# Last down projection: three units of seven block products, weights moving, and the residual turned by the matmul engine

## What was changed

The last down projection becomes three units: the 22 feature tiles are taken as 11 pairs, in groups of 4, 4 and 3 pairs. In a unit, the first and the second tile of each pair, and the two sequences (for g) or the two halves of the output columns (for w_down), make 2 x 2 blocks. Sums of blocks are formed on VectorE (the first on GpSimd), and seven products per unit give the four output blocks. Each product has 2 token tiles, 4 (or 3) tiles of features and 3 matmuls: 2 x 11 x 3 x 7 = 462 in all. Partial results are copied between PSUM banks by ScalarE to seed the next product, and added to the token tiles y_t after each unit. Operands are split for each product: ACT makes u_hi of a weight block of up to 128x2048 and one operand part of 128x1024, GpSimd and VectorE the rests. The residual is turned by 32 matmul-engine transposes against the identity, eight behind each of four products of units 1 and 2, and added by VectorE from PSUM. The final norm's order of work changes with it. Loads are blocks of 1 MB into six buffers.

```diff
+LAST = DEPTH - 1
+GROUPS_OF = ((0, 4), (4, 4), (8, 3))
+NU = len(GROUPS_OF)
+A11, A12, S2, S1, S3, S4, A22 = range(7)
+NP = 7
...
+    UA, UB, UC, UD = (0, 7), (1, 2), (4, 5), (3, 6)
+    U_BANKS = (UA, UA, UB, UD, UC, UB, UC)
+    Z12, Z13 = LAST * SZ + SZ - 2, LAST * SZ + SZ - 1
...
+        return (b11_at(u), b21_at(u), t2_at(u), b11_at(u), B12_AT, B22_AT, b21_at(u))[i]
+    def u_count(u, i, t=1):
+        return 2 * (NP * u + i) + t + 1
+    def sum_count(u, k):
+        return 4 * u + k
...
+                sp.wait_ge(s_add, 4 * Z12 + 4)
+                sp.wait_ge(s_lo, 4 * Z12 + 4)
+                load_block(0, 0, 0)
+                sp.wait_ge(block_done, 7 * Z12 + 6)
+                load_block(0, 0, 1)
+                sp.wait_ge(s_add, 4 * Z13 + 4)
+                sp.wait_ge(s_lo, 4 * Z13 + 4)
+                load_block(0, 1, 0)
+                load_block(0, 1, 1)
+                sp.wait_ge(block_done, 7 * Z13 + 6)
+                load_block(1, 0, 0)
+                reload()
...
+                def unit_lo(u, i):
+                    x, n = NP * u + i, GROUPS_OF[u][1]
+                    pool.wait_ge(u_hi_ok, x + 1)
+                    nc.gpsimd.tensor_tensor(u_lo[x % 2][:, 1:n, :], fw[w_at(u, i)][:, 1:n, :], f32(u_hi[x % 2][:, 1:n, :]),
+                                            ALU.subtract).then_inc(u_lo_pool, 1)
+                def rest(u, j):
+                    pool.wait_ge(o_hi_ok, NP * u + j + 1)
+                    if j == S1:
+                        pool.wait_ge(o_sum_ok, 4 * u + 2)
+                    nc.gpsimd.tensor_tensor(o_rest(u, j), o_source(u, j), f32(o_hi[j][:, 0:GROUPS_OF[u][1], :]), ALU.subtract)\
+                      .then_inc(o_lo_pool, 1)
...
+                unit_lo(0, 0)
+                pool.wait_ge(fw_in[B12_AT], 16)
+                pool.wait_ge(u_lo_vector, 1)
+                pool.wait_ge(u_lo_pool, 1)
+                nc.gpsimd.tensor_tensor(fw[0][:, :, :], fw[B12_AT][:, :, :], fw[0][:, :, :], ALU.subtract).then_inc(u_sum_ok, 1)
+                for x in range(NU * NP):
+                    u, i = x // NP, x % NP
+                    if x + 1 < NU * NP:
+                        unit_lo((x + 1) // NP, (x + 1) % NP)
+                    if i < 4:
+                        rest(u, (S1, S3, S4, A22)[i])
+                continue
             split(S_D)
...
+            def unit_hi(u, i):
+                x, n, f = NP * u + i, GROUPS_OF[u][1], w_at(u, i)
+                if i in (0, 1):
+                    sc.wait_ge(fw_in[f], b1_in(u))
+                elif i == 5:
+                    sc.wait_ge(fw_in[f], b2_in(u))
+                else:
+                    sc.wait_ge(u_sum_ok, sum_count(u, {2: 2, 3: 1, 4: 3, 6: 4}[i]))
+                if x < 2:
+                    sc.wait_ge(block_done, 7 * (Z12, Z13)[x] + 7)
+                else:
+                    sc.wait_ge(u_done, u_count(0, x - 2))
+                nc.scalar.activation(u_hi[x % 2][:, 0:n, :], fw[f][:, 0:n, :], ACT.Copy).then_inc(u_hi_ok, 1)
+            def operand(u, j):
+                t0, n = GROUPS_OF[u]
+                if u == 0:
+                    sc.wait_ge(block_done, 7 * Z13 + {A11: 1, A12: 2, S2: 3, S1: 7, S3: 4, S4: 5, A22: 6}[j])
+                else:
+                    sc.wait_ge(u_done, u_count(u - 1, j))
+                if j in (A11, A12, A22):
+                    sc.wait_ge(gated_ok, (l * FSLOT + t0 + n - 1) * 2 + 2)
+                else:
+                    sc.wait_ge(o_sum_ok, 4 * u + {S1: 1, S2: 2, S3: 3, S4: 4}[j])
+                nc.scalar.activation(o_hi[j][:, 0:n, :], o_source(u, j), ACT.Copy).then_inc(o_hi_ok, 1)
...
+            def first_seed(u, t):
+                sc.wait_ge(u_done, u_count(u, 0, t))
+                if u == 0:
+                    sc.wait_ge(conv2_ok, conv_n(l, SZ - 2, 1))
+                else:
+                    sc.wait_ge(c12_ok, 2 * (u - 1) + t + 1)
+                nc.scalar.activation(bank[UB[t]][:, :], bank[UA[t]][:, :], ACT.Copy).then_inc(u_seeded, 1)
...
+                    unit_hi(0, 0)
+                    for j in (A11, A12):
+                        operand(0, j)
                 seed(z, 2)
...
+                for x in range(NU * NP):
+                    u, i = x // NP, x % NP
+                    if i == 1:
+                        first_seed(u, 1)
+                    if i == 3:
+                        second_seed(u, 1)
+                    if x + 1 < NU * NP:
+                        unit_hi((x + 1) // NP, (x + 1) % NP)
+                    if x == 0:
+                        block_centre(SZ - 1, 0)
+                    if i == 0:
+                        first_seed(u, 0)
+                    if x == 0:
+                        block_centre(SZ - 1, 1)
+                        operand(0, S1)
+                        operand(0, S3)
+                    if i < 2:
+                        operand(u, (S4, A22)[i])
+                    elif u + 1 < NU:
+                        operand(u + 1, i - 2)
+                    if i == 2:
+                        second_seed(u, 0)
+                    first = {(0, 2): C11, (0, 5): C22, (0, 6): C12, (1, 0): C21}
+                    if (u, i) in first:
+                        for t in range(2):
+                            first_out(first[u, i], t)
...
+            def block_sum_of(u, k):
+                n = GROUPS_OF[u][1]
+                b11, b21, t2 = (fw[f][:, 0:n, :] for f in (b11_at(u), b21_at(u), t2_at(u)))
+                b22, b12 = fw[B22_AT][:, 0:n, :], fw[B12_AT][:, 0:n, :]
+                x = NP * u
+                if k == 1:
+                    ve.wait_ge(fw_in[B12_AT], b2_in(u))
+                    ve.wait_ge(u_lo_vector, x + 1)
+                    ve.wait_ge(u_lo_pool, x + 1)
+                    out, left, right = b11, b12, b11
+                if k == 2:
+                    ve.wait_ge(fw_in[B22_AT], b2_in(u))
+                    ve.wait_ge(u_sum_ok, sum_count(u, 1))
+                    if u == 0:
+                        ve.wait_ge(block_done, 7 * Z13 + 6)
+                    else:
+                        ve.wait_ge(u_lo_vector, x)
+                        ve.wait_ge(u_lo_pool, x)
+                    out, left, right = t2, b22, b11
+                if k == 3:
+                    out, left, right = b12, b22, b12
+                if k == 4:
+                    ve.wait_ge(u_lo_vector, x + 2)
+                    ve.wait_ge(u_lo_pool, x + 2)
+                    ve.wait_ge(u_sum_ok, sum_count(u, 3))
+                    out, left, right = b21, b21, t2
+                nc.vector.tensor_tensor(out, left, right, ALU.subtract).then_inc(u_sum_ok, 1)
+            def operand_sum(u, k):
+                t0, n = GROUPS_OF[u]
+                a11, a12, a21, a22 = (g_block(g_f32, u, half, req) for req in range(REQS) for half in range(2))
+                s1, s2, s4 = s1_sum[:, 0:n, :], s2_sum[:, 0:n, :], s4_sum[u % 2][:, 0:n, :]
+                if k == 1:
+                    ve.wait_ge(gated_ok, (l * FSLOT + t0 + n - 1) * 2 + 2)
+                if u == 0 and k != 3:
+                    ve.wait_ge(block_done, 7 * Z13 + {1: 2, 2: 3, 4: 5}[k])
+                elif (u, k) == (1, 4):
+                    ve.wait_ge(block_done, 7 * Z13 + 7)
+                elif k == 4:
+                    ve.wait_ge(u_done, u_count(u - 2, S4))
+                elif k != 3:
+                    ve.wait_ge(u_done, u_count(u - 1, {1: S1, 2: S2}[k]))
+                if k > 1:
+                    ve.wait_ge(o_sum_ok, 4 * u + k - 1)
+                out, left, right, op = ((s1, a21, a22, ALU.add), (s2, s1, a11, ALU.subtract), (a21, a11, a21, ALU.subtract),
+                                        (s4, a12, s2, ALU.subtract))[k - 1]
+                nc.vector.tensor_tensor(out, left, right, op).then_inc(o_sum_ok, 1)
...
+            def rest(u, j):
+                ve.wait_ge(o_hi_ok, NP * u + j + 1)
+                ve.wait_ge(o_sum_ok, 4 * u + (3 if j == A11 else 4))
+                nc.vector.tensor_tensor(o_rest(u, j), o_source(u, j), f32(o_hi[j][:, 0:GROUPS_OF[u][1], :]), ALU.subtract)\
+                  .then_inc(o_lo_vector, 1)
...
+            def out_sum(u, which, t, added):
+                i, tile, half, done = part_of(which, t)
+                ve.wait_ge(u_done, u_count(u, i, t))
+                ve.wait_ge(done, 2 * u + t)
+                if added is not None:
+                    ve.wait_ge(x_added, added)
+                if u == NU - 1 and which in (C22, C12):
+                    ve.wait_ge(m5_added, TOK)
+                y = y_t[tile][:, y_cols(half)]
+                nc.vector.tensor_tensor(y, bank[U_BANKS[i][t]][:, :], y, ALU.add).then_inc(done, 1)
...
+            def residual(k):
+                ve.wait_ge(x_turned, k + 1)
+                ve.wait_ge(c11_ok if k < 2 else c21_ok, (3, 4, 3, 4)[k])
+                ve.wait_ge(c12_ok if k < 2 else c22_ok, (1, 2, 3, 4)[k])
+                if k == 3:
+                    ve.wait_ge(m5_added, TOK)
```

(247 more changed lines are left out.)

137 lines of the change are left out of this document (81 added, 56 removed).

## The program it belongs to

```python
def conv_gated_mlp(h, w_up, conv_w, conv_b, w_down):
    up = h @ w_up
    ...
    conv = sum(pad[:, j:j + s] * conv_w[j] for j in range(CONV_W)) + conv_b
    a, b = jnp.split(conv, 2, axis=-1)
    return (jax.nn.gelu(a) * b) @ w_down
...
        x = x + conv_gated_mlp(rmsnorm(x, g_ffn[l]), w_up[l], conv_w[l], conv_b[l], w_down[l])
    return rmsnorm(x, g_final)
```

## The kernel as it stood

| | before |
|---|---|
| median of three runs | 1682.71 us |
| span of the profiled execution | 1681.6 us |
| PE busy | 1673.0 us (99%) |
| PEld busy | 1445.6 us (86%) |
| DVE busy | 1004.9 us (60%) |
| ACT busy | 832.6 us (50%) |
| POOL busy | 805.6 us (48%) |

### Profiler output for the unedited kernel

How to read it: one execution, slowest core, us unless ns; L and a number is a source line. 1 busy time by engine, 2 the same in 40 slices (tenths; PEclk the granted TensorE clock), 3 DMA queues, 4 the chain that set the end, 5 groups by cost and what they waited for, 6 DMA issues and landing times.

```text
span 1681.6 us, 24045 instructions
## 1 busy us (share of the span) xinstructions
PE 1673.0 (99%) x8873; PEld 1445.6 (86%) x8873; DVE 1004.9 (60%) x1640; ACT 832.6 (50%) x1509; POOL 805.6 (48%) x808
## 2 busy tenths in 40 slices
PE   9999999999999999999999999999999999999998
PEld 7888888888888899988888888888888888999886
DVE  4778876533338967661246788755333489666642
ACT  4676754222245566662255667432223555667322
POOL 3444332433354788854344334334333547888432
PEclk9999999999999999999999999999999999999999
DMA  7422223233333333342352222322342423333422
GB/s 253 136 76 76 76 97 105 75 100 112 129 135 100 101 101 101 102 162 94 97 197 82 94 76 76 101 97 78 100 150 85 142 98 101 101 101 101 163 95 82
DMA packets 147319, 182.77 MB, mean 109 GB/s; under 512 B 3040, under 2 KB 130706, under 8 KB 146194
## 3 DMA queue, kind: packets, MB, share of 16 engines
q1 hardware_dynamic: 147090, 181.35, 32.6%
q10 hardware_dynamic: 128, 0.09, 0.0%
HBM read 170.92 MB, written 10.50 MB: 108 GB/s over the span
## 4 chain that ended last, share of the span: by engine, by line
PE 98%; ACT 0%; DVE 0%; POOL 0%; issue 0%; ACTq 0%; POOLq 0%
PE banks L1852 19%; PE banks L1853 19%; PE banks L1854 19%; PE banks L2088 6%; PE banks L2093 5%; PE banks L2089 5%; PE banks L1887 3%; PE banks L1888 3%; PE banks L1889 3%; PE banks L2167 2%; PE banks L2169 2%; PE banks L2168 2%; PE banks L1916 2%; PE banks L1943 2%; PE banks L2018 1%; PE banks L1927 1%
## 5 line engine op out<-in xcount | busy, mean ns | idle before, releaser
L630 POOL TENSOR_TENSOR w_lo<-raw,w_hi 128x256 fp32r<-128x256 f32 x636 | 514.2, 843 | 784.9 <-ACT w_hi L732 784.9
L1852 PE MATMUL banks<-xg_hi,w_hi 128*128 128x512 f32 x896 | 350.2, 391 | 0.0
L1853 PE MATMUL banks<-xg_lo,w_hi 128*128 128x512 f32 x896 | 349.1, 390 | 0.0
L1854 PE MATMUL banks<-xg_hi,w_lo 128*128 128x512 f32 x896 | 348.7, 389 | 0.0
L1279 DVE TENSOR_TENSOR w_lo<-raw,w_hi 128x768 fp32r<-128x768 f32 (+2 forms) x118 | 100.9, 855 | 175.0 <-ACT w_hi L731 174.8
L1854 PEld LDWEIGHTS banks<-xg_hi,w_lo 128*128 128x128 f32 x896 | 168.2, 188 | 35.5
L1852 PEld LDWEIGHTS banks<-xg_hi,w_hi 128*128 128x128 f32 x896 | 168.4, 188 | 33.8 <-issue 0.2
L1853 PEld LDWEIGHTS banks<-xg_lo,w_hi 128*128 128x128 f32 x896 | 168.4, 188 | 33.5 <-issue 0.2
L731 ACT ACTIVATE w_hi<-raw 128x768 fp32r<-128x768 f32 (+2 forms) x119 | 87.4, 735 | 173.4 <-PE banks L1854 87.9
L732 ACT ACTIVATE w_hi<-raw 128x1280 fp32r<-128x1280 f32 (+3 forms) x119 | 158.8, 1335 | 0.0
L673 POOL TENSOR_TENSOR a_lo<-raw,a_hi 128x1024 fp32r<-128x1024 f32 (+1 forms) x56 | 104.9, 1874 | 40.2 <-ACT a_hi L1042 40.2
(11 more groups left out here) (239 smaller groups left out, 3845.2 us busy)
## 6 DMA issues: line engine op xcount, KB each, us to landing
raw<-in_w_in SPq DMA_DIRECT2D x55, 1024.0 KB, 5.1
raw<-in_w_up SPq DMA_DIRECT2D x44, 1024.0 KB, 5.1
raw<-in_w_br SPq DMA_DIRECT2D x16, 1024.0 KB, 5.0
raw<-in_w_down SPq DMA_DIRECT2D x12, 1024.0 KB, 5.1
x_spill<-x_res SPq DMA_DIRECT2D x4, 2048.0 KB, 7.4
x_res<-x_spill SPq DMA_DIRECT2D x4, 2048.0 KB, 9.5
raw<-in_w_out SPq DMA_DIRECT2D x8, 1024.0 KB, 5.1
raw<-in_w_down SPq DMA_DIRECT2D x8, 896.0 KB, 4.7
```

The source lines that it names most:

```text
L630: last = nc.gpsimd.tensor_tensor(w_lo[p_][:, k, :], raw[p_][:, k, :], f32(w_hi[p_][:, k, :]), ALU.subtract)
L1852: nc.tensor.matmul(out, w_hi[w][:, k, cols], x_hi[:, a, :], start=first and k == 0, stop=False)
L1853: nc.tensor.matmul(out, w_hi[w][:, k, cols], x_lo[:, a, :], start=False, stop=False)
L1854: mm = nc.tensor.matmul(out, w_lo[w][:, k, cols], x_hi[:, a, :], start=False, stop=last and k == kt - 1)
```

## On the chip

New time over old: 1.0228, so slower.

The changed kernel took 1722.32 us, the median of four runs (1720.88 to 1723.46); the kernel before took 1682.74 us beside them. The ratio is 1.0228, 95% interval 1.0213 to 1.0243: slower by 2.3%, where 0.4% faster was forecast.

What follows compares the result with a forecast made beforehand. PE was taken to bound the stage: 14.9 us saved, less 4.5 for transposes, 1.7 for the seam, 1.5 for stalls and 1.0 for the tail, gives 6.2 us less, 1676.5 us, with a range of 1670.5 to 1682.5 us.

Steps and rivals of the forecast that it cites:

- GpSimd's load against PE: Steady part of the last down projection: GpSimd's weight and operand rests take 34.8 us in a unit of 38 us.
- 0.5 us to spare: GpSimd's rests fit beside PE's products in the steady part, with this margin at the tightest product.
- 1.5 us of stalls: Allowance for PE waiting in the steady part of the last down projection, because GpSimd's rests fit only tightly.
- The strongest way to the other side: ScalarE split plus GpSimd rest outlasts a product; PE waits about 1 us before each of 21: 1686 us; slower by over 0.3%: 0.09.
- The seam: Behind the last up block, PE idles 1.7 us while VectorE does its last block sum and one operand sum.
- 14.9 less for 66 matmuls: Last down projection: matmuls go from 528 to 462, at 0.226 us each, all on the path.
- 32 transposes: 128x128 transposes of the residual come back on PE and cost 4.5 us; VectorE's turning leaves but was off the path.
- The tail: After the last matmul start, now 6.9 us: two token tiles' norms come close together on ScalarE, 1 us more.

## Review

### Why the prediction was wrong

**The main cause.** VectorE's operations with two SBUF inputs and GpSimd's operations that read SBUF exclude each other, and the change puts both on the way to every product. In the changed kernel a sum of 2048 columns on VectorE takes 2.28 us while GpSimd is idle and up to 5.62 us while it works, a rest of 512 columns 0.68 and up to 2.89 us; GpSimd's rest of 1536 columns goes from 3.5 to 4.4 us. PE then waits: 33.0 us of idleness in place of 0.2, of which 25.5 us for VectorE's rests of 512 columns. With GpSimd's work in this stage cut to almost nothing (low parts of the product are left out), and VectorE's left as it was, the kernel took 1677.4 us in place of 1722.3. With GpSimd writing for about as long but reading in one operation only, it took 1682.1 us, and VectorE's rests of 512 columns and sums of 2048 had means of 0.686 and 2.288 us, as beside an idle GpSimd. With all of GpSimd's work given to VectorE it took 1690.6 us, so VectorE's amount of work is not the cause either.

The Trainium skill, page "SBUF — State Buffer", section "Who interferes with whom", says that a VectorE instruction with two SBUF inputs contends with a GpSimd instruction that reads SBUF, not with one that only writes it. The runs agree with both halves: 2.89 against 0.68 us beside a reading GpSimd, 0.69 us beside a writing one. The same page of the Trainium skill, section "SBUF: two separate sides", says that the pair of ports the two engines share is held for a whole instruction. The timelines agree: a VectorE sum begun during a GpSimd rest ended 2.15 us after that rest, about its whole time alone (2.28 us), and a GpSimd rest of 8 columns (0.20 us alone) took 2.25 us behind a VectorE sum.

**The step that failed.** The prediction checked GpSimd's load against PE by itself, 34.8 us in a unit of 38 us with 0.5 us to spare, and allowed 1.5 us of stalls. It did not cost VectorE's load in the steady part at all, and so missed that the two loads are added wherever they read SBUF: in place of 1.5 us, PE stood 25.5 us in this stage for VectorE's rests of 512 columns. By the short times VectorE has, in a unit of four feature pairs, four sums of 2.28, four of 1.22, three operand rests of 1.22 and seven weight rests of 0.69 us: 22.5 us. With GpSimd's 34.8 this is 57 us against 38 of PE, or 115 us for the two units of four pairs. The two took 112.9 us, from the first matmul of the first unit to the first of the third:

```profile
1563.22 0.77 PE L2512 MATMUL banks<-u_hi,o_hi 128*128 128x512 f32 x1
...
1676.14 0.39 PE L2512 MATMUL banks<-u_hi,o_hi 128*128 128x512 f32 x1
```

The sum is an estimate, and the agreement partly chance: each engine also stands idle at times, and small parts of their operations overlap.

The 0.5 us to spare does not come out of the forecast's own numbers either: a product with both rests asks 3.6 + 2.4 = 6.0 us of GpSimd against 5.4 of PE, four times in a row, and only the unit as a whole fits. This slip cost nothing, since PE was idle 0.2 us in the 21 products when GpSimd only wrote.

The evidence lay in the trace of before: VectorE's rests of 1024 columns had a mean of 1319 ns where the short time is 1.22, and GpSimd's groups of five rests of 256 columns took 5.57 us at 1550 us, beside VectorE's work, and 3.52 us at 1579 us without it. It cost that kernel next to nothing (0.2 us of idle PE), because VectorE had little of this work there. GpSimd's two groups, each of five rests:

```profile
1550.08 5.57 POOL L630 TENSOR_TENSOR w_lo<-raw,w_hi 128x256 fp32r<-128x256 f32 x5 [2.75 <-ACT w_hi L732]
...
1579.35 3.52 POOL L630 TENSOR_TENSOR w_lo<-raw,w_hi 128x256 fp32r<-128x256 f32 x5 [3.78 <-ACT w_hi L732]
```

**The strongest way to the other side** was named as GpSimd's chain with its full queue, which makes PE wait about 1 us before each of 21 products, at 1686 us. The symptom was right, PE waiting for rests, but the cause and the size were not: with GpSimd occupied about as long by writes alone, PE's idle time was 6.2 us, of which 0.2 us in those products. The 1686 us was also added up wrongly: 21 us of waits in place of the 1.5 us of stalls give about 1696 us. No run lengthened GpSimd's chain without adding reads, so what the chain adds once the exclusion has stretched it is not separated.

**The clock.** PE's busy time rose by 2.5 us although the work fell. In the kernel with GpSimd's work cut it was 117.8 us at a granted clock of 1.00, in the changed kernel 131.4 us at 0.91. So the waits cost twice: 29.6 us more idle time between these two kernels, and 13.6 us more of matmul time, with matmuls at the lower level after the waits; in the last up block the starts went from 0.12 to 0.21 us apart behind a wait of 5.7 us. The prediction had no term for it. That the waits bring the low clock is read from the traces, which show it behind each of the changed kernel's five waits of over 4 us; no run has the waits without it.

**The seam.** The prediction put 1.7 us of idle PE behind the last up block. The wait was inside the block and was longer: two operand sums, placed in VectorE's queue ahead of the block's own sums, took 4.49 and 5.33 us beside GpSimd's rest and block sum in place of 1.22 each, and PE stood for 5.7 us. With GpSimd's work cut, PE waited 1.59 us at the place of the forecast, so that term was right for a kernel without the exclusion. But another 1.62 us, in every kernel with the change, had no term: in the last up block PE waits for a copy by ScalarE, which has the first splits of the new stage ahead of it in its queue.

**What was right, and what was luck.** Once GpSimd's work is cut to almost nothing, the sum comes out: 1677.4 us measured against 1676.5 predicted. In the profiled run of that kernel, PE's busy time from 1546 us is 11.1 us less than before (117.8 against 128.9), about the 14.9 less for 66 matmuls and 4.1 more for 32 transposes (4.5 were forecast). Its idle time is 3.4 us against 1.7 for the seam and 1.5 for stalls, but that the two agree is partly luck: 1.59 us stood at the seam, 0.2 us was stalls, and 1.62 us was the wait for ScalarE, which had no term. The tail was mis-sized: 8.6 us behind the last matmul against 6.5 before, 2 us more where 1 was forecast. With GpSimd busy but writing, PE's idle time was 2.8 us longer, all of it behind the one operation that still read, and the time of 1682.1 us was level with the 1682.7 of the kernel before.

### What to carry to other kernels

In this case the forecast failed for want of one sum. Before giving work to VectorE and GpSimd together, add up the time of VectorE's operations with two SBUF inputs and of GpSimd's operations that read SBUF, and compare the sum, not each part, with the engine that is to stay the limit. Operations whose second input is in PSUM may stand beside GpSimd (0.68 to 0.70 us for 512 columns here, whatever GpSimd did), and a shared task can be faster wholly on VectorE (here by 31.7 us). A saving of TensorE work that leaves it waiting can be charged twice: here 29.6 us of waits went with 13.6 us of slower matmuls.

### What the runs showed of the hardware that was not expected

- The exclusion is by turns: operations of 2.28 and 3.5 us (their times alone) that meet take about as long as one after the other, and in the profile the one that waits is shown as busy. VectorE's 151 us busy in the changed kernel held about 85 us of work, by its busy time with GpSimd's work cut.
- A GpSimd memset of 1536 columns takes 1.38 us, and beside such memsets VectorE's two-input operations of 512 columns took 0.681 to 0.695 us.
- Transposes of 128x128 float32 by TensorE in groups of eight cost 0.13 us each (4.1 us for 32).
